# Moving elementwise operations between VectorE, ScalarE and GpSimd, and splitting two dependency keys, in a two-layer decoder step

## What was changed

Six things, with the values the environment leaves as defaults:

- LayerNorm 2 does its two gain/bias operations on VectorE for tiles with an even number and on GpSimd for the others; LayerNorm 1 stays on GpSimd. The scheduler's modelled cost of these operations is also lowered (`f` from 1.5 to 1.0).
- The copy of `KTOK` from PSUM goes from VectorE to ScalarE.
- The masked copies `KM` go from VectorE to GpSimd.
- The key `CWT` (convolution weights, six loads) becomes one key for each load, and the convolution waits for the three of its layer.
- The key `SCT` (convolution states of the samples, eight loads) becomes one key for each load, and all eight are to wait for the load of tile 6 of `R`.
- The scheduler keeps two tables for inspection that do not alter its choice. `CAR` copies stay on VectorE.

```diff
+LN2_ENG = tuple(_os.environ.get('LN2_ENG', 'dve,pool').split(','))
+KTOK_ENG = _os.environ.get('KTOK_ENG', 'act')
+KM_ENG = _os.environ.get('KM_ENG', 'pool')
+CAR_ENG = _os.environ.get('CAR_ENG', 'dve')
+LN1_ENG = tuple(_os.environ.get('LN1_ENG', 'pool').split(','))
...
-            dma("sp", CWT[:, l, j, :], conv_w[l, j].rearrange("(cc c) -> c cc", c=128), [], ["CWT"],
+            dma("sp", CWT[:, l, j, :], conv_w[l, j].rearrange("(cc c) -> c cc", c=128), [], [("CWT", l * 3 + j)],
...
-                    sc[l_, :, :, cc * 128:(cc + 1) * 128].rearrange("b j c -> c b j"), [], ["SCT"],
-                    allow_slow_non_contiguous=True)
+                    sc[l_, :, :, cc * 128:(cc + 1) * 128].rearrange("b j c -> c b j"), [("R", min(6, NPT))],
+                    [("SCT", l_ * 4 + cc)], allow_slow_non_contiguous=True)
...
-        tt(Ri, Ri, LNG, ALU.mult, [rk, "LNG"], [rk], eng="pool")
-        tt(Ri, Ri, LNB, ALU.add, [rk, "LNB"], [rk], eng="pool")
+        tt(Ri, Ri, LNG, ALU.mult, [rk, "LNG"], [rk], eng=affine_eng, f=1.0)
+        tt(Ri, Ri, LNB, ALU.add, [rk, "LNB"], [rk], eng=affine_eng, f=1.0)
...
-                cp_(KTOK[:, j, :], ktp, [PS(pb2)], ["KTOK"])
+                cp_(KTOK[:, j, :], ktp, [PS(pb2)], ["KTOK"], eng=KTOK_ENG)
...
-                        ts(km, KTOK[:, j, :], GM[:, g:g + 1], ALU.mult, ["KTOK", "GMP", "GMS"], [kmk])
+                        ts(km, KTOK[:, j, :], GM[:, g:g + 1], ALU.mult, ["KTOK", "GMP", "GMS"], [kmk], eng=KM_ENG)
...
+                CWK = [("CWT", l * 3 + j_) for j_ in range(3)]
...
-                    ts(ACC, U[:, 2:2 + n], w2, ALU.mult, ["U", "CWT"], [kacc])
+                    ts(ACC, U[:, 2:2 + n], w2, ALU.mult, ["U"] + CWK, [kacc])
...
-                layer_norm_tile(i, l, False)
+                layer_norm_tile(i, l, False, affine_eng=LN1_ENG[i % len(LN1_ENG)])
...
-                        layer_norm_tile(i, l, l == DEPTH - 1)
+                        layer_norm_tile(i, l, l == DEPTH - 1, affine_eng=LN2_ENG[i % len(LN2_ENG)])
```

More of the change, by code:

```diff
@@ L192, in schedule @@
         rtime = [0.0] * n
+        crit_dep = {}
+        op_prev_on_eng = {}
+        last_on_eng = {}
+        self.crit_dep = crit_dep
+        self.op_prev_on_eng = op_prev_on_eng
         tile_ops = {}
@@ L315, in schedule @@
                     rtime[s] = f + sync_lat
+                    crit_dep[s] = idx
+            op_prev_on_eng[idx] = last_on_eng.get(e)
+            last_on_eng[e] = idx
             done[e][k] = True
@@ L612, in cp_ @@
         if eng == "act":
-            S.add("act", lambda e: e.copy(out=out, in_=in_), reads, writes, cost=220.0 + 0.83 * fsz(out))
+            S.add("act", lambda e: e.copy(out=out, in_=rs(in_)), reads, writes, cost=220.0 + 0.83 * fsz(out))
         else:
@@ L677, in late_input_loads, with layer_norm_tile @@
                 dma("sp", SCT[:, (l_ * 4 + cc) * 16:(l_ * 4 + cc + 1) * 16, :],
-                    sc[l_, :, :, cc * 128:(cc + 1) * 128].rearrange("b j c -> c b j"), [], ["SCT"],
-                    allow_slow_non_contiguous=True)
+                    sc[l_, :, :, cc * 128:(cc + 1) * 128].rearrange("b j c -> c b j"), [("R", min(6, NPT))],
+                    [("SCT", l_ * 4 + cc)], allow_slow_non_contiguous=True)
     ln_ctr = [0]
-    def layer_norm_tile(i, l, final_out):
+    def layer_norm_tile(i, l, final_out, affine_eng="pool"):
         k = ln_ctr[0] % 4
@@ L916, in build_program @@
                 if is_p:
-                    cp_(U[:, 0:2], CAR[:, cc, :], ["CAR"], ["U"])
+                    cp_(U[:, 0:2], CAR[:, cc, :], ["CAR"], ["U"], eng=CAR_ENG)
                     tt(U[:, 2:2 + n], zC, ZH, ALU.mult, [PS(pb), kzh, "U"], ["U"])
-                    ts(ACC, U[:, 2:2 + n], w2, ALU.mult, ["U", "CWT"], [kacc])
-                    stt(ACC, U[:, 1:1 + n], w1, ACC, ALU.mult, ALU.add, ["U", "CWT", kacc], [kacc])
-                    stt(ACC, U[:, 0:n], w0, ACC, ALU.mult, ALU.add, ["U", "CWT", kacc], [kacc])
-                    cp_(CAR[:, cc, :], U[:, n:n + 2], ["U"], ["CAR"])
+                    ts(ACC, U[:, 2:2 + n], w2, ALU.mult, ["U"] + CWK, [kacc])
+                    stt(ACC, U[:, 1:1 + n], w1, ACC, ALU.mult, ALU.add, ["U", kacc] + CWK, [kacc])
+                    stt(ACC, U[:, 0:n], w0, ACC, ALU.mult, ALU.add, ["U", kacc] + CWK, [kacc])
+                    cp_(CAR[:, cc, :], U[:, n:n + 2], ["U"], ["CAR"], eng=CAR_ENG)
                 else:
@@ L925, in build_program @@
                     v3 = lambda ap: ap.rearrange("p (b t) -> p b t", t=8)
-                    cp_(U3[:, :, 0:2], SCT[:, (l * 4 + cc) * 16:(l * 4 + cc + 1) * 16, :], ["SCT"], ["U"])
+                    cp_(U3[:, :, 0:2], SCT[:, (l * 4 + cc) * 16:(l * 4 + cc + 1) * 16, :], [("SCT", l * 4 + cc)], ["U"])
                     tt(U3[:, :, 2:10], v3(zC), v3(ZH), ALU.mult, [PS(pb), kzh, "U"], ["U"])
-                    ts(v3(ACC), U3[:, :, 2:10], w2, ALU.mult, ["U", "CWT"], [kacc])
-                    stt(v3(ACC), U3[:, :, 1:9], w1, v3(ACC), ALU.mult, ALU.add, ["U", "CWT", kacc], [kacc])
-                    stt(v3(ACC), U3[:, :, 0:8], w0, v3(ACC), ALU.mult, ALU.add, ["U", "CWT", kacc], [kacc])
+                    ts(v3(ACC), U3[:, :, 2:10], w2, ALU.mult, ["U"] + CWK, [kacc])
+                    stt(v3(ACC), U3[:, :, 1:9], w1, v3(ACC), ALU.mult, ALU.add, ["U", kacc] + CWK, [kacc])
+                    stt(v3(ACC), U3[:, :, 0:8], w0, v3(ACC), ALU.mult, ALU.add, ["U", kacc] + CWK, [kacc])
                     cp_(CTAIL[:, cc * 16:(cc + 1) * 16, :], U3[:, :, 8:10], ["U"], ["CTAIL"])
```

## The program it belongs to

```python
def _layer(x, s_hgrn, conv_buf, lb, w_in, conv_w, onorm_g, w_out, ln1_g, ln1_b, w_ff1, w_ff2, ln2_g, ln2_b):
    proj = x @ w_in
    q, f_pre, i_val, g, gate_b, gate_c, h = split(proj)          # 7 blocks of 512 columns
    o, s_new = _hgrn2(silu(q), log_f(f_pre, lb), 1 - f, i_val, s_hgrn)   # chunked linear recurrence
    o = o * rsqrt(mean(o * o) + RMS_EPS) * onorm_g * silu(g)
    u = gate_c * h
    full = concatenate([conv_buf, u], axis=1)
    conv_out = sum(conv_w[j] * full[:, j:j + t_len] for j in range(3))
    yc = gate_b * conv_out
    mix = concatenate([o, yc]) @ w_out
    x = layer_norm(ALPHA * x + mix, ln1_g, ln1_b)
    hid = square(relu(x @ w_ff1))
    x = layer_norm(ALPHA * x + hid @ w_ff2, ln2_g, ln2_b)
    return x, s_new, full[:, t_len:]
# two layers; prompt (from zero states) and sample (from given states)
```

## Baseline

| | |
|---|---|
| time, median of 2 runs | 2360.52 us (2355.08 to 2365.96) |
| profiled execution: its own time / span of its slowest core | 2317.66 us / 2316.1 us |
| spans of the 8 cores | 2290.6 to 2316.1 us |
| busy: PE, DVE, ACT, POOL | 1733.4 (75%), 1418.8 (61%), 790.2 (34%), 394.1 us (17%) |
| PE busy, 116 to 174 us | 27.88 of 58.00 us |
| PE / DVE busy, 174 to 460 us (mixer, layer 0) | 207.46 / 215.13 of 286.00 us |
| PE / POOL busy, 1120 to 1230 us (from layer 0 to layer 1) | 60.35 / 81.19 of 110.00 us |
| PE / POOL busy, 2100 to 2316 us (end) | 172.88 / 78.62 of 216.00 us |
| chain that ended last, by engine | PE 62%; DVE 9%; issue 9%; DMA 9%; ACT 6%; SPq 3%; POOL 0% |

### One profiled run, no edit

One profiled execution on the slowest core, in us unless ns is written; L12 is line 12 of the kernel. 1 busy time (PEld: TensorE's weight loads), 2 busy tenths in 40 slices (PEclk: granted clock), 3 DMA queues, 4 the chain that ended last, 5 costly groups with the idle time before them and its releaser, 6 DMA issues.

```text
span 2316.1 us, 34359 instructions; the slowest of 8 cores (2290.6 to 2316.1 us)
## 1 busy us (share of the span) xinstructions
PE 1733.4 (75%) x10600; PEld 1010.7 (44%) x10764; DVE 1418.8 (61%) x2575; ACT 790.2 (34%) x1833; POOL 394.1 (17%) x241
## 2 busy tenths in 40 slices
PE   4547777775387999999837766777525999999983
PEld 2325555553343444444325555555423444444441
DVE  2247777777333566565785877777823455565576
ACT  3235555554121111111344555555402211111133
POOL 1011111112110000000680221111211000000049
PEclk7779899897598999999968988889857999999996
DMA  9920000003999961110116000000189999222002
GB/s 135 211 2 1 1 1 1 1 1 83 120 45 17 39 82 32 31 19 9 29 33 114 1 1 1 1 1 1 46 90 69 47 37 56 38 37 37 1 37 118
DMA packets 141682, 94.26 MB, mean 41 GB/s; under 512 B 75712, under 2 KB 123840, under 8 KB 141504
## 3 DMA queue, kind: packets, MB, share of 16 engines
q0 software_dynamic: 44288, 60.82, 26.6%
q1 hardware_dynamic: 97216, 31.23, 11.6%
HBM read 126.50 MB, written 17.97 MB: 62 GB/s over the span
## 4 chain that ended last, share of the span: by engine, by line
PE 62%; DVE 9%; issue 9%; DMA 9%; ACT 6%; SPq 3%; another core or an unknown queue 0%; POOL 0%; DVEq 0%; ACTq 0%; POOLq 0%
PE ps L575 60%; ACT arena L587 6%; DMA hs<-arena 5%; DVE arena L594 5%; SPq L622 3%; PE ps L579 2%; DVE arena L607 2%; DMA arena<-conv_w 1%; DMA arena<-sc 1%; DVE arena L763 1%; DMA arena<-sh 1%; DMA arena<-w_in 1%; DVE arena L691 0%; DVE arena L690 0%
## 5 line engine op out<-in xcount | busy, mean ns | idle before, releaser
L575 PE MATMUL ps<-arena 128*128 128x512 bf16 (+4 forms) x9920 | 1641.3, 325 | 342.6 <-ACT arena L613 80.8
L575 PEld LDWEIGHTS ps<-arena 128*128 128x128 bf16 x10084 | 931.2, 102 | 1039.7 <-issue 424.7
L594 DVE TENSOR_TENSOR arena<-ps,arena 128x512 f32<-128x512 f32 (+5 forms) x928 | 550.1, 599 | 399.3 <-PE ps L575 212.8
L587 ACT ACTIVATE arena<-ps 128x512 f32<-128x512 f32 (+3 forms) x846 | 404.1, 492 | 1125.8 <-PE ps L575 892.7
L594 POOL TENSOR_TENSOR arena<-arena 128x1024 f32<-128x1024 f32 x136 | 324.8, 2416 | 1015.3 <-ACT arena L587 972.5
L587 ACT ACTIVATE arena<-arena 128x256 f32<-128x256 f32 (+7 forms) x890 | 359.2, 446 | 234.0 <-DVE arena L594 73.7
L607 DVE SCALAR_TENSOR_TENSOR arena<-ps,arena 128x512 bf16<-128x512 f32 (+3 forms) x392 | 226.5, 581 | 222.5 <-ACT arena L587 207.0
L594 DVE TENSOR_TENSOR arena<-arena 128x256 f32<-128x256 f32 (+4 forms) x276 | 216.3, 793 | 119.2 <-DMA hs<-arena 61.1
L579 PE MATMUL ps<-arena 128*128 128x128 f32 (+1 forms) x680 | 107.6, 300 | 221.8 <-ACT arena L587 166.5
L579 PEld LDWEIGHTS ps<-arena 128*128 128x128 f32 (+1 forms) x680 | 82.5, 150 | 246.5 <-issue 242.2
L622 POOL DMA_DIRECT2D arena<-w_ff x32 | 26.4, 827 | 689.5 <-PE ps L575 587.4
(11 more groups left out here) (12 smaller groups left out, 23.0 us busy)
## 6 DMA issues: line engine op xcount, KB each, us to landing
arena<-w_ff POOLq DMA_DIRECT2D x32, 1024.0 KB, 36.4
arena<-w_in POOLq DMA_DIRECT2D x14, 1024.0 KB, 27.1
arena<-xp SPq DMA_DIRECT2D x16, 512.0 KB, 8.6
arena<-sh SPq DMA_DIRECT2D x32, 256.0 KB, 4.6
hs<-arena POOLq DMA_DIRECT2D x32, 256.0 KB, 4.3
yp<-arena SPq DMA_DIRECT2D x16, 512.0 KB, 2.6
arena<-w_out POOLq DMA_DIRECT2D x2, 2048.0 KB, 58.5
arena<-ln_g SPq DMA_DIRECT2D x4, 512.0 KB, 37.3
```

Of the source, the lines that this page charges most:

```text
L575: S.add("pe", lambda e: e.matmul(rs(out), lhsT=lhsT, rhs=rhs, start=start, stop=stop), reads, writes, cost=max(64, fsz(rhs)) / 2.4 + 8.0)
L587: S.add("act", lambda e: e.activation(out=out, in_=rs(in_), func=func, **kw), reads, writes, cost=220.0 + 0.83 * fsz(in_))
L594: S.add(eng, lambda e: e.tensor_tensor(out=out, in0=rs(a), in1=rs(b), op=op), reads, writes, cost=ecost(eng, fsz(out), f))
```

## Expected

The prediction took the pace to be set by conv_w waits at the start, GpSimd's in-order queue between the layers, and the mixers, mostly matmuls. 27 + 12 + 3 + 6 = 48 us off 2360.5 gives 2312 us, range 2262 to 2350.

## Measured

The edit saved 1.7% of the run time.

With the change the kernel takes 2315.0 us (median of 35 runs) against 2333.87 us for the kernel before (median of 34 runs); the ratio is 0.9833 with a 95% interval of 0.9799 to 0.9866, so 1.67% faster. Applied to the 2360.52 us from which I forecast, that is 39 us.

A forecast was written before the change was run, and what follows sets the result against it.

The forecast's parts named there:

- the start: First convolution waiting for six serialised conv_w loads: split keys and held-back sc loads remove nearly all of it, 27 us gained.
- between the layers: GpSimd issues the last w_in loads behind LayerNorm 2; half of these operations go to VectorE, 12 us gained.
- the end: End of the kernel: 3 us gained, forecast together with the LayerNorm 2 split.
- the mixers: VectorE gives up 35.1 us of masked copies and 14.3 us of KTOK copies; 6 us gained, GpSimd's copies being slower.
- The side on which I saw the risk: GpSimd's masked copies behind LayerNorm 1: 18 passes cost 90 us against 42 gained, 2408 us; slower by over 2%, chance 0.10.

## Afterwards

### Why the prediction was right, and where its sum was not

I forecast 2312 us, 48 us less than before, as a sum of 27 us at the start, 12 us between the layers, 3 us at the end and 6 us in the mixers. The measured ratio of 0.9833 is 39 us on the same base. The direction, the main cause and the range (2262 to 2350 us) were right. The start and the end were mis-sized, and a loss of 19 us in the sample tiles was put at nothing. That the sum came near is in part luck: the start brought 13 us more than I gave it, which makes up for most of that loss. That 2312 us lies so near to the measured 2315.0 us is luck too, for the two times of the kernel before from which I started (2360.52 us) lay 27 us above its median over all runs (2333.87 us). I gave "faster by over 2%" the larger chance, 0.47 against 0.43 for "within 2%"; it was 1.67%.

**The main cause is the split key of the convolution weights.** The six small loads of conv_w had one dependency key, so each waited for the one before it, in an in-order queue that was also full of other loads; the last was issued at 120 us, and the first convolution needed only the three of its own layer. With that one key split and nothing else changed, all six are issued in the first 7 us, and the first layer's prompt state is stored at 474.5 us instead of 515.7 us, 41 us earlier. With the whole change it is 475.7 us, no earlier. With the moves between engines but the old keys the stop stays (TensorE idle 20.27 us at one spot) and the ratio to before is 1.003 (0.994 to 1.012). With both keys split and every operation on its old engine the ratio is 0.987 (0.976 to 0.997); the median of the cores is then 39 us faster than before, and with the whole change beside it 42 us.

**The start was under-sized: 27 us forecast, 40 us measured.** I read the price from the one long stop of TensorE, 22.64 us, and a little for the queue. The stop was only its visible end. From 75.5 to 133.4 us TensorE was busy for 11.5 us before and for 41.5 us with the key split: while the convolution was held up, the output projection behind it and most of the next pair's work was held up as well, and what did run, ran piece by piece between waits. The forecast named both keys; holding the loads of sc back added nothing to the start (474.5 us without it, 478.1 and 479.2 us with it). Of the 40 us the keys alone bring 36.5 to 41.2 us in three executions, so the moves add little here.

**Between the layers: 12 us forecast, 10 us measured.** From the first load of w_in of layer 1 to the first scan of that layer's second pair on VectorE it took 164.8 us before and 154.4 us after (151.9 and 154.1 us in two more jobs), and TensorE's one long wait on this way went from 28.1 to 5.8 us. With LayerNorm 2 put back wholly on GpSimd the wait is back (26.9 us) and the way takes 169.5 us. GpSimd's queue was the place that the forecast named: it runs in order, and four loads of w_in that stood behind all of its LayerNorm work, 109 us after the second load, now leave 64 us after it. That the earlier loads, and not the first pair's earlier work on VectorE and ScalarE, end the wait was not tested apart; the trace names ScalarE as what ended it. VectorE paid as forecast: 1493 ns for an operation, 1.56 us estimated. For the whole time the price of that split is not settled: with LayerNorm 2 wholly on GpSimd the ratio to before went to 0.999 (0.992 to 1.006), but the median of the cores was still 24 us faster than before, and 10 us slower than with the whole change.

**The mixers: a gain of 6 us forecast, a loss measured, and that is the step that failed.** I wrote that the copies taken from VectorE were hardly on the chain of waits and that GpSimd would be slower at them, counted 6 us of gain, and thought of the prompt pairs alone. There it came to about that: in layer 0 the prompt state is stored 8 us earlier with the moves alone (507.3 against 515.7 us; with the keys split 470.9 to 475.7 us with the moves and 474.5 to 479.2 us without), and in layer 1 the way from the second pair to the stored state is unchanged (370.7 us before, 371.2 us after). But the sample tile makes sixteen of these copies one after another, each ahead of its matmuls, in the queue that also issues the stores of the states. There 1.57 us in place of 0.38 us shows: the way through the sample tile went from 71.3 and 70.3 us to 81.7 and 79.4 us, 19 us in both layers, and with the copies back on VectorE, all else as after, it was 70.2 and 72.1 us. TensorE waited 21.8 us for these copies in one sample tile, and 4.5 us for VectorE's operations of this kind with the copies there. The prompt pairs of the kernel after do better with the copies on GpSimd all the same: with them on VectorE the way from the first load of w_in to layer 1's prompt state took 533.3 us in place of 525.6 us. The whole time with the copies back on VectorE, 0.976 (0.963 to 0.990) of before, is not set apart from that of the change.

**The end: 3 us forecast, 1 us measured** (226.4 to 225.2 us from the last chunk's first load to the last store), which is nothing.

So the stretches that can be told apart sum to 40 + 9 + 1 - 19 = 31 us, where I had 48; the 9 us are the whole way from the first load of w_in to layer 1's prompt state (534.9 to 525.6 us). The measured 39 us holds the other 8 us, which I can't assign. They are not more than the feed-forward stretches change by themselves (870.9 to 899.3 us for one kernel in three jobs). The side on which I saw the risk, GpSimd's copies queueing behind LayerNorm 1 in every pair of tiles for 90 us, did not come about: copies and LayerNorm shared the queue, but the pairs became no slower.

**What stays open.** Beside the whole change at 0.980 (0.972 to 0.988) the keys alone stood at 0.987 (0.976 to 0.997). On the median core they are 3 us apart, so the rest of that difference is in the slowest cores, and in the profiled executions it lies in the feed-forward stretches, not where the moves act directly. Whether the moves shorten those stretches, or the difference is chance, the runs don't settle.

### What to carry to other kernels

A dependency key that covers several loads makes them a chain, and in an in-order queue that chain takes in everything that stands between them; look in the queue's timeline for small loads of one tensor that are issued far apart, and split the key by the reader. Price a stop by the busy time of the whole stretch around it, not by the idle time at the one instruction that shows it. Before an operation goes to a slower engine, look for the place where it is repeated in series, and for the loads and stores that this engine's queue issues in order.

### What the runs showed of the hardware that I had not expected

A tiny VectorE operation can take as long as a GpSimd operation that runs beside it. The two timelines before, VectorE and then GpSimd, around 1113 us (slowest core):

```profile
1112.85 0.16 DVE L607 SCALAR_TENSOR_TENSOR arena<-arena 128x1 f32<-128x1 f32 x1 [0.28 <-ACT arena L587]
...
1115.50 1.74 DVE L607 SCALAR_TENSOR_TENSOR arena<-arena 128x1 f32<-128x1 f32 x1 [0.56 <-ACT arena L587]
```

```profile
1114.88 2.34 POOL L594 TENSOR_TENSOR arena<-arena 128x1024 f32<-128x1024 f32 x1 [15.87 <-ACT arena L587]
```

The same operation on one element per partition takes 0.16 us alone and 1.74 us beside GpSimd, and ends at 1117.24 us, when GpSimd's ends (1117.22 us). The Trainium skill, "SBUF — State Buffer", section "SBUF: two separate sides", says that VectorE and GpSimd share a pair of SBUF ports by an exclusive lock that is held for a whole instruction, also against a VectorE operation with two SBUF inputs, as this one has; this trace agrees, by these numbers. So VectorE's busy time holds waits of this kind, and the change shortens them: of VectorE's work 35.1 + 14.3 us left and 53.7 us of LayerNorm 2 came, 4 us more, and yet its busy time fell by 27 us. Most of these 31 us are in the scan, in which nothing was changed, before and then after:

```profile
L763 DVE TENSOR_TENSOR_SCAN arena<-arena 128x256 f32<-128x256 f32 x64 | 66.9, 1064 | 4.7 <-ACT arena L587 4.2
```

```profile
L776 DVE TENSOR_TENSOR_SCAN arena<-arena 128x256 f32<-128x256 f32 x64 | 47.2, 755 | 8.2 <-ACT arena L600 7.6
```

The 128x512 operation with all operands in SBUF went from 779 to 698 ns. All eight cores agree (VectorE busy 1418.8 to 1422.7 us before, 1388.4 to 1391.9 us after); that the waits are the reason for all 31 us is inferred. It is not the amount of GpSimd's work alone that counts: with the masked copies back on VectorE, and so less on GpSimd, the scan took 930 ns, and with LayerNorm 2 wholly on GpSimd 833 ns (medians of the cores).

The feed-forward stretches of one kernel differ by up to 28 us between jobs, and within one execution by 51 us between cores (857 to 908 us after), more than most of what this change does elsewhere.
